# Interleaving four emission threads of a retention and RG-LRU layer: a list scheduler on simulated time in place of fixed weights

## The chip, the cores and the metric

The kernel runs on the 8 cores of one Trainium2 chip. Each core takes one of the 8 batch entries and runs the same program on its own data; the cores exchange nothing. The metric is the device time of the slowest core, in microseconds (us). Lower is better.

## The reference

One layer on x of shape (8, 8192, 1024), float32. For each batch entry:

```
h = layer_norm(x)
q, k, v, g_ret, x_lru, g_lru, m_ret, m_lru = split(h @ w_in)      # 512,512,1024,1024,1024,1024,1024,1024
ret = chunk_retention(rotary(q), rotary(k), v)                    # 4 heads, state carried along the sequence
ret = head_group_norm(ret)
ret_branch = (silu(g_ret) * ret) @ w_ret_proj
hl  = rg_lru(causal_conv4(x_lru))                                 # gated linear recurrence along the sequence
lru_branch = (silu(g_lru) * hl) @ w_lru_proj
merged = sigmoid(m_ret + b0) * ret_branch + sigmoid(m_lru + b1) * lru_branch
out = layer_norm(alpha * h + merged @ w_out)
```

The two recurrences (the retention state and the RG-LRU carry) run along the sequence, so the kernel walks through the sequence in order.

## The kernel before

The sequence of 8192 is cut into 16 macro tiles `m` of 512 rows, each of 4 subtiles `s` of 128 rows. The weights are 20 units of 1 MB in bf16. They are streamed for every macro tile through a ring of 4 SBUF slots (`ring`): a slot comes free when the last matmul of its unit has been emitted (`done`), and `prefetch` then issues the load of the next unit in the order in which the units are first used. The first macro tile loads float32 weights through the POOL queue and writes them back as bf16 (`wscr`); all later ones load from there through the SP queue.

The work of one macro tile is written as six Python generators ("threads"). A thread emits some instructions, then yields. What it emits goes to five in-order instruction lists (PE, ACT, DVE, POOL, SP); the waits are derived from the tiles read and written. So the order in which the threads are resumed is the order of the instructions on every engine, and nothing else sets it.

- A: layer norm of x (DVE, POOL), 8 transposes per subtile (PE, `pb<-identf,hA`), copy to `hT` (ACT). 6 steps per subtile.
- B: q, k, v projections (units 0 to 3, 16 groups of 8 matmuls, `pb<-ring,hT`); rotary on DVE and POOL for q and k (`rA`, `rB`, `qkr`, `kdec`), copies on ACT for v.
- C: retention, two passes of two heads. A pass has 4 subtiles of 9 steps each (transpose, `qkT` copy on ACT, small matmuls, mask `sTm` on DVE, small matmuls, state update on DVE, statistics on DVE, four tiny POOL operations ending in `gnm`, `xhat` on ACT) and then 4 gate columns `cl` of 4 steps (8 matmuls and 4 transposes on PE, two activations into `rA` and `rB`, one DVE operation, one POOL product into `retT`).
- D: RG-LRU in 4 pairs of columns, the two of a pair in lockstep: 32 matmuls in all, 6 convolution operations on DVE, `xcb` and 4 small matmuls, activations, two scans on DVE, POOL products into `lruT`. 13 yields per pair.
- E: the merge, 8 columns `c` with a weight unit each: four groups of 8 matmuls (gate `MR`, gate `ML`, `PR` from `retT`, `PL` from `lruT`), two tanh on ACT, two DVE operations, one POOL sum into `mrg`. 6 steps per column.
- F: the output projection (16 matmuls per subtile, `pb<-ring,mrg`), residual and layer norm (DVE, POOL), store.

After a start with A, B and then C, D, A of the first tiles, the loop over `m` has two phases. Phase 1 runs B(m+1) with F(m-1). Phase 2 runs E(m), C(m+1), D(m+1) and A(m+2). Each thread draws its PSUM banks from a small pool: E and A share banks 5 to 7, C has 0 and 1, D has 2 to 4. `interleave` resumes the threads in turn, each as many times per round as its weight says: B 2 and F 1; E 1, C 2, D 1 and A 1. With 48 steps of E, 104 of C and 52 of D, these three end within a few rounds of one another.

Of the kernel before, what the change touches and what calls it, by code (L numbers as in the profile page):

```python
# [22 lines left out]
ENGS = ("pe", "act", "dve", "pool", "sp")  # L23
# [7 lines left out]
class Sched:  # L31
    def __init__(self, nc, stack, dry=False):
        self.nc = nc
        self.stack = stack
        self.dry = dry
        self.sem = {}
        if not dry:
            for e in ENGS:
                self.sem["E_" + e] = stack.enter_context(nc.semaphore("E_" + e))
        self.cnt = {e: 0 for e in ENGS}  # L40
        self.dcnt = {}
        self.waited = {e: {} for e in ENGS}
        self.lastw = {}
        self.readers = {}
        self.ops = {e: [] for e in ENGS}

    def dsem(self, name):
        if name not in self.dcnt:
            if not self.dry:
                self.sem[name] = self.stack.enter_context(self.nc.semaphore(name))  # L50
            self.dcnt[name] = 0
        return name

    def _deps(self, eng, reads, writes):
        deps = {}

        def add(rec):
            s, v, src = rec
            if src == eng and eng == "pe":
                return  # L60
            if deps.get(s, 0) < v:
                deps[s] = v
        for k in reads:
            if k in self.lastw:
                add(self.lastw[k])
        for k in writes:
            if k in self.lastw:
                add(self.lastw[k])
            for s, (v, src) in self.readers.get(k, {}).items():
                add((s, v, src))  # L70
        waits = []
        for s, v in deps.items():
            if self.waited[eng].get(s, 0) >= v:
                continue
            self.waited[eng][s] = v
            waits.append((s, v))
        return waits
# [11 lines left out]
            self.lastw[k] = rec  # L89
            self.readers[k] = {}  # L90

    def op(self, eng, fn, reads=(), writes=(), inc=True):
        waits = self._deps(eng, reads, writes)
        if inc:
            self.cnt[eng] += 1
            v = self.cnt[eng]
        else:
            v = self.cnt[eng] + 1
        self._record(("E_" + eng, v, eng), reads, writes)
        self.ops[eng].append((waits, fn, ("E_" + eng, 1) if inc else None))  # L100

    def dma(self, q, dsem, out, in_, reads=(), writes=(), **kw):
        self.dsem(dsem)
        waits = self._deps(q, reads, writes)
        self.dcnt[dsem] += 16
        v = self.dcnt[dsem]
        self._record((dsem, v, "dma:" + dsem), reads, writes)
        self.ops[q].append((waits, lambda e, o=out, i=in_: e.dma_start(out=o, in_=i, **kw), (dsem, 16)))

# [98 lines left out]
def interleave(gens_w):  # L208
    gens = [[g, w, True] for g, w in gens_w]
    while any(a for _, _, a in gens):  # L210
        for ent in gens:
            if not ent[2]:
                continue
            for _ in range(ent[1]):
                try:
                    next(ent[0])
                except StopIteration:
                    ent[2] = False
                    break


def interleave_bg(gens_w, bg_w):
# [34 lines left out]
def build_program(n_macro=NM):  # L257
    nc = bass.Bass("TRN2", target_bir_lowering=False)
    x_d = nc.dram_tensor("x", [SEQ, D], F32, kind="ExternalInput").ap()
    wpack_d = nc.dram_tensor("wpack", [NU, 128, 4096], F32, kind="ExternalInput").ap()  # L260
# [8 lines left out]
    wscr_d = nc.dram_tensor("wscr", [NU, 128, 4096], BF16, kind="Internal").ap()  # L269
# [5 lines left out]
    with contextlib.ExitStack() as st:  # L275
        def T(name, shape, dt):
            return st.enter_context(nc.sbuf_tensor(name, shape, dt))
# [13 lines left out]
        ring = [T("ring%d" % i, [128, 4096], BF16) for i in range(RING)]  # L291
# [44 lines left out]
        def PK(i):  # L336
            return "pb%d" % i

        def emit_all(S, seq, record):
            um = {"resident": {}, "nissued": 0, "free": list(range(RING))}  # L340

            def issue_unit(mu):
                m, u = mu
                slot = um["free"].pop(0)
                um["nissued"] += 1
                um["resident"][mu] = slot
                rk = ("ring", slot)
                if m == 0:
                    S.dma("pool", "wc%d" % slot, ring[slot][:], wpack_d[u], writes=[rk], max_dma_last_dim=4096)
                if m == 0:  # L350
                    S.dma("act", "ws%d" % slot, wscr_d[u], ring[slot][:], reads=[rk], writes=[("wscr", u)])
                else:
                    S.dma("sp", "wr%d" % slot, ring[slot][:], wscr_d[u], reads=[("wscr", u)], writes=[rk])

            def prefetch():
                if seq is None:
# [161 lines left out]
            def Cthread(m, pool):  # L518
                for hp in range(2):
                    yield from Cpass(m, hp, pool)  # L520
# [162 lines left out]
            def Ethread(m, pool):  # L683
                hTm = hT[m % 3]
                for c in range(8):
                    u = 10 + c
                    slot = use(m, u)
                    rk = ("ring", slot)
                    ei = 0
                    bMR, bML, bPR, bPL = pool.get(), pool.get(), pool.get(), pool.get()  # L690
                    for kc in range(8):
                        S.op("pe", f_mm(pb[bMR][:], slab(slot, 0, kc), hTm[:, kc, :], kc == 0, kc == 7),
                             reads=hT_all(m, kc) + [rk], writes=[PK(bMR)], inc=(kc == 7))
                    yield
                    for kc in range(8):
                        S.op("pe", f_mm(pb[bML][:], slab(slot, 1, kc), hTm[:, kc, :], kc == 0, kc == 7),
                             reads=hT_all(m, kc) + [rk], writes=[PK(bML)], inc=(kc == 7))
                    S.op("act", f_act(tr_[ei][:], pb[bMR][:], AF.Tanh, bias=dq[:, Q_HBM0, c:c + 1], scale=0.5), reads=[PK(bMR), "dq2"], writes=[("tr", ei)])
                    yield
                    for kc in range(8):  # L700
                        S.op("pe", f_mm(pb[bPR][:], slab(slot, 2, kc), retT[m % 2][:, kc, :], kc == 0, kc == 7),
                             reads=[("retT", m % 2, kc), rk], writes=[PK(bPR)], inc=(kc == 7))
                    S.op("act", f_act(tl_[ei][:], pb[bML][:], AF.Tanh, bias=dq[:, Q_HBM1, c:c + 1], scale=0.5), reads=[PK(bML), "dq3"], writes=[("tl", ei)])
                    yield
                    for kc in range(8):
                        S.op("pe", f_mm(pb[bPL][:], slab(slot, 3, kc), lruT[m % 2][:, kc, :], kc == 0, kc == 7),
                             reads=[("lruT", m % 2, kc), rk], writes=[PK(bPL)], inc=(kc == 7))
                    done(m, u)
                    S.op("dve", f_stt(tr_[ei][:], tr_[ei][:], 1.0, pb[bPR][:], ALU.add, ALU.mult), reads=[("tr", ei), PK(bPR)], writes=[("tr", ei)])
                    yield  # L710
                    S.op("dve", f_stt(tl_[ei][:], tl_[ei][:], 1.0, pb[bPL][:], ALU.add, ALU.mult), reads=[("tl", ei), PK(bPL)], writes=[("tl", ei)])
                    yield
                    S.op("pool", f_tt(mrg[:, c, :], tr_[ei][:], tl_[ei][:], ALU.add), reads=[("tr", ei), ("tl", ei)], writes=[("mrg", c)])
                    yield
# [40 lines left out]

            run_gen(Athread(0, BankPool(S, [6, 7])))
            run_gen(Bthread(0, BankPool(S, [4, 5, 6, 7])))
            th = [(Cthread(0, BankPool(S, [0, 1])), 2), (Dthread(0, BankPool(S, [2, 3, 4])), 1)]
            if n_macro > 1:
                th.append((Athread(1, BankPool(S, [5])), 1))  # L760
            interleave(th)
            for m in range(n_macro):
                th = []
                if m + 1 < n_macro:
                    th.append((Bthread(m + 1, BankPool(S, [4, 5, 6, 7])), 2))
                if m >= 1:
                    th.append((Fthread(m - 1, BankPool(S, [0, 1, 2, 3])), 1))
                interleave(th)
                pEA = BankPool(S, [5, 6, 7])
                th = [(Ethread(m, pEA), 1)]  # L770
                if m + 1 < n_macro:
                    th.append((Cthread(m + 1, BankPool(S, [0, 1])), 2))
                    th.append((Dthread(m + 1, BankPool(S, [2, 3, 4])), 1))
                if m + 2 < n_macro:
                    th.append((Athread(m + 2, pEA), 1))
                interleave(th)
            run_gen(Fthread(n_macro - 1, BankPool(S, [0, 1, 2, 3])))
            S.wait_all("pool", [("obuf", 0), ("obuf", 1)] + [("hscr", n_macro - 1, s) for s in range(NS)])
            S.wait_all("sp", [("ring", i) for i in range(RING)] + [("hA", 0), "rot"])
# [4 lines left out]
        S = Sched(nc, st)  # L784
# [97 lines left out]
```

How the kernel before makes its waits and increments, by code:

```python
        def run(eng_name, e):  # L117
            for waits, fn, inc in me.ops[eng_name]:
                for s, v in waits:
                    e.wait_ge(me.sem[s], v)
                if fn is None:
                    continue
                inst = fn(e)
                if inc is not None:
                    inst.then_inc(me.sem[inc[0]], inc[1])
```

## Time and profile before

| what | value |
|---|---|
| median of 3 runs | 3760.41 us (3750.33 to 3769.54) |
| profiled execution | 3755.02 us, of which the span of the slowest core is 3753.5 us |
| PE busy | 2876.0 us, 77% of the span |
| DVE, POOL, ACT busy | 58%, 41%, 40% |
| mean granted TensorE clock, by core | 0.884 to 0.890 |

The span reaches from the first to the last instruction; the profiled execution's own time is 1.5 us longer. "Busy" counts time in which an instruction of the engine ran; PE's matmuls are pipelined, so a busy PE is not a PE at its peak. "Idle before" is the time an engine stood still just before an instruction, put down to what ended it.

### The profile page before, as it was taken

The numbers are of one execution on the slowest core, as the hardware profiler recorded it, in microseconds if no ns is written. First come the engines' busy times: TensorE is split into PE (matmuls) and PEld (weight loads), VectorE is DVE, ScalarE is ACT, GpSimd is POOL, SyncE is SP. The second block draws the span as 40 slices with busy tenths as digits, with TensorE's granted clock in tenths as the row PEclk, the third lists the DMA queues.
The fourth block names the chain that finished last, engine by engine and source line by source line (L and its number), as shares of the span: only waits on it lengthen the run. The fifth ranks groups of instructions, "written<-read, shape, count | busy, mean of one in ns | idle before, by whom it ended". The sixth has DMA issues, their size and how long they took to land.

```text
span 3753.5 us, 46662 instructions; the slowest of 8 cores (3739.4 to 3753.5 us)
## 1 busy us (share of the span) xinstructions
PE 2876.0 (77%) x13056; PEld 1327.5 (35%) x13056; DVE 2191.3 (58%) x3601; ACT 1506.1 (40%) x2370; POOL 1547.6 (41%) x2141
## 2 busy tenths in 40 slices
PE   1456667878878888887878888787878878888876
PEld 1222333334333333433333333333333333333332
DVE  2352545666565666656566665656666565666454
ACT  0242432535435353543525344353535435353541
POOL 1233334453443445434344534434454343445332
PEclk9778888898988898998988989988899988899998
DMA  7514445243342534424253433425333242534233
GB/s 186 135 58 114 128 112 189 103 142 141 114 165 105 182 109 141 146 104 163 107 182 113 143 134 111 165 105 182 107 143 145 106 166 104 182 113 141 101 110 145
DMA packets 97500, 501.47 MB, mean 134 GB/s; under 512 B 10208, under 2 KB 10336, under 8 KB 56288
## 3 DMA queue, kind: packets, MB, share of 16 engines
q1 hardware_dynamic: 65376, 389.43, 29.6%
q0 software_dynamic: 28992, 88.09, 8.1%
q10 hardware_dynamic: 2880, 20.97, 1.4%
q8 instruction: 111, 1.82, 0.2%
q14 instruction: 141, 1.16, 0.1%
HBM read 431.35 MB, written 88.08 MB: 138 GB/s over the span
## 4 chain that ended last, share of the span: by engine, by line
PE 36%; DVE 23%; issue 13%; POOL 10%; DMA 9%; ACT 8%; DVEq 1%; ACTq 0%; SPq 0%; POOLq 0%
PE pb L180 34%; DVE xc L162 5%; DMA ring<-wpack 4%; DVE obuf L162 2%; ACT ta L154 2%; POOL grs L158 2%; POOL rA L158 2%; DMA obuf<-x 2%; DVE ti L670 2%; DVE gst L571 2%; DVE S L162 2%; DVE hA L162 2%; POOL kdec L158 1%; ACT L154 1%; PE pb L184 1%
## 5 line engine op out<-in xcount | busy, mean ns | idle before, releaser
L180 PE MATMUL pb<-hT,ring 128*128 128x512 bf16 x5120 | 1309.8, 410 | 103.2 <-DVE rA L162 88.1
L180 PEld LDWEIGHTS pb<-hT,ring 128*128 128x128 bf16 x5120 | 525.8, 104 | 739.5 <-issue 284.5
L180 PE MATMUL pb<-ring,hT 128*128 128x512 bf16 x2048 | 521.9, 412 | 149.8 <-DVE rB L158 132.5
L154 ACT ACTIVATE xhat<-pb,gnm,grs 128x256 f32<-128x256 f32 x256 | 130.7, 562 | 622.7 <-POOL gnm L167 599.7
L180 PEld LDWEIGHTS pb<-ring,hT 128*128 128x128 bf16 x2048 | 208.9, 104 | 448.0 <-issue 252.8
L180 PE MATMUL pb<-xcb,rgw_sb 128*128 128x512 bf16 x256 | 131.9, 519 | 285.7 <-DVE xcb L172 144.1
L158 POOL TENSOR_TENSOR retT<-rB,rA 128x512 bf16<-128x512 f32 x128 | 204.6, 1598 | 354.1 <-DVE rA L162 354.0
L162 DVE SCALAR_TENSOR_TENSOR xc<-xl,vecs_sb,xc 128x512 f32<-128x512 f32 x384 | 294.7, 781 | 29.4 <-ACT xc L154 1.8
L176 ACT CAST qkr<-rA 128x512 bf16<-128x512 f32 x64 | 39.6, 619 | 647.0 <-POOL rA L158 587.2
L180 PE MATMUL pb<-retT,ring 128*128 128x512 bf16 x1024 | 268.1, 409 | 0.0
L670 DVE TENSOR_TENSOR_SCAN ti<-av,carry,ta 128x512 f32<-128x512 f32 x128 | 250.9, 1999 | 15.9 <-POOL ta L158 15.9
L180 PE MATMUL pb<-lruT,ring 128*128 128x512 bf16 x1024 | 241.9, 379 | 0.0
L180 PE MATMUL pb<-ring,mrg 128*128 128x512 bf16 x1024 | 230.9, 379 | 4.4 <-DVE rA L162 2.8
L158 POOL TENSOR_TENSOR grs<-gmv,small_sb 128x2 f32<-128x2 f32 x128 | 26.2, 204 | 504.9 <-DVE gmv L573 460.4
L158 POOL TENSOR_TENSOR mrg<-tr,tl 128x512 bf16<-128x512 f32 x128 | 163.0, 1273 | 148.6 <-DVE tl L162 144.0
L158 DVE TENSOR_TENSOR sTm<-pb,maskT_sb 128x256 bf16<-128x256 f32 x128 | 53.8, 420 | 282.8 <-PE pb L180 282.8
L158 DVE TENSOR_TENSOR rA<-pb,rot_sb 128x512 f32<-128x512 f32 x128 | 88.5, 691 | 209.2 <-POOL qkr L158 74.1
L184 PE MATMUL pb<-identf,hA 128*128 128x128 f32 x512 | 89.3, 311 | 152.2 <-DVE hA L162 114.3
L162 DVE SCALAR_TENSOR_TENSOR rA<-rA,pb 128x512 f32<-128x512 f32 x128 | 87.3, 682 | 191.5 <-ACT rA L154 188.4
L162 DVE SCALAR_TENSOR_TENSOR ti<-ti,xc 128x512 f32<-128x512 f32 x128 | 88.6, 692 | 186.7 <-ACT ti L154 186.7
L154 ACT ACT_TABLE_LOAD x129 | 165.5, 1283 | 58.9 <-DMA vecs_sb<-vecs 22.9
L158 POOL TENSOR_TENSOR ta<-ta,ti 128x512 f32<-128x512 f32 x128 | 169.6, 1346 | 36.9 <-DVE ta L162 36.5
(84 smaller groups left out, 4719.7 us busy)
## 6 DMA issues: line engine op xcount, KB each, us to landing
ring<-wscr SPq DMA_DIRECT2D x300, 1024.0 KB, 5.6
obuf<-x SPq DMA_DIRECT2D x64, 512.0 KB, 5.8
hscr<-hA POOLq DMA_DIRECT2D x64, 512.0 KB, 5.9
hA<-hscr SPq DMA_DIRECT2D x64, 512.0 KB, 4.0
out<-obuf POOLq DMA_DIRECT2D x64, 512.0 KB, 3.4
ring<-wpack POOLq DMA_DIRECT2D x20, 1024.0 KB, 10.3
wscr<-ring ACTq DMA_DIRECT2D x20, 1024.0 KB, 4.2
rot_sb<-rot SPq DMA_DIRECT2D x16, 256.0 KB, 5.6
```

What stands on the lines that cost most here:

```text
L154: return lambda e: e.activation(out, in_, func, **kw)
L158: return lambda e: e.tensor_tensor(out, a, b, op)
L162: return lambda e: e.scalar_tensor_tensor(out, a, sc, b, op0, op1)
L176: return lambda e: e.copy(out, in_)
L180: return lambda e: e.matmul(out, lhsT, rhs, start=start, stop=stop)
L184: return lambda e: e.transpose(out, in_, ident)
L571: S.op("dve", lambda e, hl=hl, bO=bO: e.bn_stats(gs_[:, hl * 6:(hl + 1) * 6], pb[bO][:, hl * 256:(hl + 1) * 256]), reads=[PK(bO)], writes= ...
L670: S.op("dve", lambda e, c=c, di=di: e.tensor_tensor_scan(ti[di][:], av[di][:], ta[di][:], carry[:, c:c + 1], ALU.mult, ALU.add), reads=[(" ...
```

## The change

Every emitted operation is now also booked in a model of time: its engine's free time, the finish of what it depends on plus 0.2 us, and a flat price by engine (PE 0.25 us per matmul or transpose, ACT 0.65, DVE 0.6, POOL 0.9; a DMA lands 4.0 us after its start, weight loads 7.0 or 12.0). `schedule` resumes the thread whose last step finished earliest by the model. It takes the place of `interleave` in the start and in both phases; every thread starts a phase at time 0. E draws its four PSUM banks one by one, each just before its group of matmuls, and no longer four at once. No instruction is added or removed.

```diff
+    COST = {"pe": 0.25, "act": 0.65, "dve": 0.6, "pool": 0.9, "sp": 0.1}
...
+    def op(self, eng, fn, reads=(), writes=(), inc=True, cost=None):
...
+        c = self.COST[eng] if cost is None else cost
+        start = max(self.eng_free[eng], self.dep_fin + (0.0 if eng == "pe" else 0.2))
+        fin = start + c
+        self.eng_free[eng] = fin
+        self.fin[("E_" + eng, v)] = max(fin, self.fin.get(("E_" + eng, v), 0.0))
+        if fin > self.step_fin:
+            self.step_fin = fin
...
+        lat = kw.pop("lat", 4.0)
+        start = max(self.eng_free[q], self.dep_fin + 0.2)
+        self.eng_free[q] = start + 0.1
+        self.fin[(dsem, v)] = start + lat
...
+def schedule(S, gens):
+    ready = [0.0 for _ in gens]
+    alive = [True for _ in gens]
...
+    while any(alive):
+        i = min((k for k in range(len(gens)) if alive[k]), key=lambda k: ready[k])
+        S.step_fin = ready[i]
+        try:
+            next(gens[i])
+            ready[i] = S.step_fin
+        except StopIteration:
+            alive[i] = False
...
-                    bMR, bML, bPR, bPL = pool.get(), pool.get(), pool.get(), pool.get()
+                    bMR = pool.get()
...
-                    th.append((Bthread(m + 1, BankPool(S, [4, 5, 6, 7])), 2))
+                    th.append(Bthread(m + 1, BankPool(S, [4, 5, 6, 7])))
...
-                    th.append((Fthread(m - 1, BankPool(S, [0, 1, 2, 3])), 1))
-                interleave(th)
+                    th.append(Fthread(m - 1, BankPool(S, [0, 1, 2, 3])))
+                schedule(S, th)
...
-                th = [(Ethread(m, pEA), 1)]
+                th = [Ethread(m, pEA)]
...
-                    th.append((Cthread(m + 1, BankPool(S, [0, 1])), 2))
-                    th.append((Dthread(m + 1, BankPool(S, [2, 3, 4])), 1))
+                    th.append(Cthread(m + 1, BankPool(S, [0, 1])))
+                    th.append(Dthread(m + 1, BankPool(S, [2, 3, 4])))
...
-                    th.append((Athread(m + 2, pEA), 1))
-                interleave(th)
+                    th.append(Athread(m + 2, pEA))
+                schedule(S, th)
```

## Rows read from the trace of the kernel before

**Rows 1.** The page's parts 1 and 2: busy time by engine, granted clock in 40 slices.

```profile
PE 2876.0 (77%) x13056; PEld 1327.5 (35%) x13056; DVE 2191.3 (58%) x3601; ACT 1506.1 (40%) x2370; POOL 1547.6 (41%) x2141
PEclk9778888898988898998988989988899988899998
```

**Rows 2.** The timeline of SP: loads of the rotary table, one at each start of phase 1.

```profile
578.62 0.52 SPq L108 DMA_DIRECT2D rot_sb<-rot  x1
...
3421.19 0.36 SPq L108 DMA_DIRECT2D rot_sb<-rot  x1
```

**Rows 3.** Busy time by stretch of one period (us, count); then clock, DMA share, GB/s.

```profile
1668.00:1725.00 57.00, 48.14 (x203) 20.89 (x202) 35.16 (x54) 8.24 (x14) 30.63 (x40) 0.89 0.54 190
...
1840.00:1888.00 48.00, 37.16 (x176) 17.62 (x175) 29.36 (x51) 25.66 (x40) 23.47 (x31) 0.94 0.24 88
...
1725.00:1888.00 163.00, 129.79 (x617) 62.28 (x616) 102.75 (x171) 86.00 (x134) 66.41 (x94) 0.90 0.32 117
```

**Rows 4.** PE's waits in phase 2 (1725 to 1888): total us, times, longest.

```profile
PE pb L180 <- DVE xcb L172: 8.6, 4, 3.3
PE pb L180 <- ACT qkT L176: 6.5, 3, 3.4
PE pb L180 <- ACT ta L154: 4.9, 4, 1.4
PE pb L180 <- DVE rA L162: 4.5, 2, 2.7
PE pb L184 <- DVE hA L162: 3.0, 1, 3.0
...
PE pb L180 <- DVE tgl L162: 2.2, 6, 0.6
```

**Rows 5.** Groups of instructions by line and form: busy us, mean ns of one, idle before.

```profile
L670 DVE TENSOR_TENSOR_SCAN ti<-av,carry,ta 128x512 f32<-128x512 f32 x128 | 250.9, 1999 | 15.9 <-POOL ta L158 15.9
L573 DVE BATCH_NORM_AGGREGATE gmv<-gst 128x2 f32<-128x6 f32 x256 | 46.5, 182 | 31.2 <-DVE gst L571 10.2
L158 DVE TENSOR_TENSOR rA<-pb,rot_sb 128x512 f32<-128x512 f32 x128 | 88.5, 691 | 209.2 <-POOL qkr L158 74.1 <-DMA rot_sb<-rot 63.5 <-POOL kdec L158 40.0
L158 POOL TENSOR_TENSOR kdec<-rA,small_sb 128x512 bf16<-128x512 f32 x64 | 88.0, 1376 | 10.6 <-POOL rA L158 3.7
L154 ACT ACT_TABLE_LOAD x129 | 165.5, 1283 | 58.9 <-DMA vecs_sb<-vecs 22.9 <-DMA ring<-wpack 20.3 <-PE pb L180 11.0
L154 ACT ACTIVATE xhat<-pb,gnm,grs 128x256 f32<-128x256 f32 x256 | 130.7, 562 | 622.7 <-POOL gnm L167 599.7 <-DMA ring<-wpack 15.3 <-POOL xl L172 7.7
```

**Rows 6.** The timeline of one subtile of C in the start, all engines.

```profile
256.64 0.62 ACT L176 COPY qkT<-pb 128x512 bf16<-128x512 bf16 x1
...
257.88 0.42 DVE L158 TENSOR_TENSOR sTm<-pb,maskT_sb 128x256 bf16<-128x256 f32 x1 [0.30 <-PE pb L180]
...
259.05 0.42 PE L180 MATMUL pb<-Sb,qkT 128*128 128x256 bf16 x1
...
261.50 0.19 POOL L158 TENSOR_TENSOR grs<-gmv,small_sb 128x2 f32<-128x2 f32 x1 [8.15 <-DVE gmv L573]
...
264.00 1.02 ACT L154 ACTIVATE xhat<-pb,gnm,grs 128x256 f32<-128x256 f32 x2 [1.05 <-POOL gnm L167]
264.91 0.58 ACT L176 COPY qkT<-pb 128x512 bf16<-128x512 bf16 x1
```

**Rows 7.** The timelines of ACT and PE at the end of a phase 2: gate columns of C.

```profile
1654.77 0.60 ACT L154 ACTIVATE rA<-pb 128x512 f32<-128x512 f32 x1 [3.45 <-PE pb L180]
...
1668.56 0.60 ACT L154 ACTIVATE rA<-pb 128x512 f32<-128x512 f32 x1 [3.11 <-PE pb L180]
...
1656.67 1.89 PE L180 MATMUL pb<-hT,ring 128*128 128x512 bf16 x8
1658.40 0.60 PE L184 MATMUL pb<-identf,xhat 128*128 128x128 f32 x4
...
1665.79 2.56 PE L180 MATMUL pb<-hT,ring 128*128 128x512 bf16 x8 [2.72 <-DVE rA L162]
```

More of the change, by code:

```diff
@@ L45, in __init__ @@
         self.ops = {e: [] for e in ENGS}
+        self.eng_free = {e: 0.0 for e in ENGS}
+        self.fin = {}
+        self.step_fin = 0.0
+        self.dep_fin = 0.0
     def dsem(self, name):
@@ L55, in _deps @@
         deps = {}
+        self.dep_fin = 0.0
         def add(rec):
             s, v, src = rec
+            f = self.fin.get((s, v), 0.0)
+            if f > self.dep_fin:
+                self.dep_fin = f
             if src == eng and eng == "pe":
@@ L90, in _record @@
             self.readers[k] = {}
-    def op(self, eng, fn, reads=(), writes=(), inc=True):
+    COST = {"pe": 0.25, "act": 0.65, "dve": 0.6, "pool": 0.9, "sp": 0.1}
+    def op(self, eng, fn, reads=(), writes=(), inc=True, cost=None):
         waits = self._deps(eng, reads, writes)
@@ L219, in interleave @@
                     break
+def schedule(S, gens):
+    ready = [0.0 for _ in gens]
+    alive = [True for _ in gens]
+    base = max(S.eng_free.values()) if False else 0.0
+    while any(alive):
[6 more added lines that the diff above has]
+            alive[i] = False
 def interleave_bg(gens_w, bg_w):
@@ L348, in issue_unit @@
                 if m == 0:
-                    S.dma("pool", "wc%d" % slot, ring[slot][:], wpack_d[u], writes=[rk], max_dma_last_dim=4096)
+                    S.dma("pool", "wc%d" % slot, ring[slot][:], wpack_d[u], writes=[rk], max_dma_last_dim=4096, lat=12.0)
                 if m == 0:
@@ L352, in issue_unit @@
                 else:
-                    S.dma("sp", "wr%d" % slot, ring[slot][:], wscr_d[u], reads=[("wscr", u)], writes=[rk])
+                    S.dma("sp", "wr%d" % slot, ring[slot][:], wscr_d[u], reads=[("wscr", u)], writes=[rk], lat=7.0)
             def prefetch():
@@ L694, in Ethread @@
                     yield
+                    bML = pool.get()
                     for kc in range(8):
@@ L699, in Ethread @@
                     yield
+                    bPR = pool.get()
                     for kc in range(8):
@@ L704, in Ethread @@
                     yield
+                    bPL = pool.get()
                     for kc in range(8):
@@ L757, in emit_all @@
             run_gen(Bthread(0, BankPool(S, [4, 5, 6, 7])))
-            th = [(Cthread(0, BankPool(S, [0, 1])), 2), (Dthread(0, BankPool(S, [2, 3, 4])), 1)]
+            th = [Cthread(0, BankPool(S, [0, 1])), Dthread(0, BankPool(S, [2, 3, 4]))]
             if n_macro > 1:
-                th.append((Athread(1, BankPool(S, [5])), 1))
-            interleave(th)
+                th.append(Athread(1, BankPool(S, [5])))
+            schedule(S, th)
             for m in range(n_macro):
@@ L764, in emit_all @@
                 if m + 1 < n_macro:
-                    th.append((Bthread(m + 1, BankPool(S, [4, 5, 6, 7])), 2))
+                    th.append(Bthread(m + 1, BankPool(S, [4, 5, 6, 7])))
                 if m >= 1:
-                    th.append((Fthread(m - 1, BankPool(S, [0, 1, 2, 3])), 1))
-                interleave(th)
+                    th.append(Fthread(m - 1, BankPool(S, [0, 1, 2, 3])))
+                schedule(S, th)
                 pEA = BankPool(S, [5, 6, 7])
-                th = [(Ethread(m, pEA), 1)]
+                th = [Ethread(m, pEA)]
                 if m + 1 < n_macro:
-                    th.append((Cthread(m + 1, BankPool(S, [0, 1])), 2))
-                    th.append((Dthread(m + 1, BankPool(S, [2, 3, 4])), 1))
+                    th.append(Cthread(m + 1, BankPool(S, [0, 1])))
+                    th.append(Dthread(m + 1, BankPool(S, [2, 3, 4])))
                 if m + 2 < n_macro:
-                    th.append((Athread(m + 2, pEA), 1))
-                interleave(th)
+                    th.append(Athread(m + 2, pEA))
+                schedule(S, th)
             run_gen(Fthread(n_macro - 1, BankPool(S, [0, 1, 2, 3])))
```

## The prediction

> **What bounds the kernel now.** I read the page's busy shares first, then the rhythm, then the two phases, then PE's waits. PE is the busiest engine, 77% of the span, at a granted clock mostly of 0.8 to 0.9 [rows 1]; no other engine passes 58%. The loads of the rotary table mark the periods: from 578.62 to 3421.19 there are 13, so 218.7 us each [rows 2]; 13 of these are 76% of the span, and what is won or lost per period is the result. Of one period, phase 1 (B and F) takes 57 us with PE busy 48.1, phase 2 (E, C, D, A) 163 us with PE busy 129.8 [rows 3]. So PE stands still 9 us in phase 1 and 33 us in phase 2. PE's six largest waits that bear on this come to 29.7 of those 33: on D's `xcb`, on C's `qkT`, on D's first tanh `ta`, on C's gate column (`rA`), on A's `hA` and on `tgl` [rows 4]. They are waits of an in-order engine for a matmul emitted too early. That is what a better order could win: 42 us per period at the very most.
>
> **What the change adds and moves.** It adds and removes no instruction, so the whole effect is order. The order follows from the prices in the diff, and I worked it out from those.
>
> First each thread alone, by the model. C, one subtile: transposes 1.0, `qkT` 0.85, four matmuls 1.0, mask 0.8, four matmuls 1.0, state 1.2, copy and statistics 3.4, four POOL operations 4.4, `xhat` 1.5: 15.2 us. One gate column: PE 3.0, ACT 1.5, DVE 0.8, POOL 1.1: 6.4. A pass is 4 x 15.2 + 4 x 6.4 = 86, both passes 172 us. D, one pair in lockstep: 4 + 4 + 4.8 + 2.6 + 3.1 + 2.7 in front, 1.5 + 1.4 + 2 + 1.4 + 3.8 behind: 31.3, four pairs 125 us. E, one column: four groups at 2.0, then 0.8 and 1.1: 9.9, eight columns 79 us. A: about 35 us.
>
> `schedule` shares the engines among them by who is ready first. It knows nothing of how much each has left. The weights did: with E 1, C 2, D 1 all three ended together. Now the thread with the longest chain ends last. Following the list step by step through the first four columns of E, and then coarsely: a column of E takes 16 to 18 us instead of 9.9, since each group queues behind a block of C or D; A is through at 75, C's first pass at 115, E's last column at about 144, D at 153. At 144 C has finished its first pass and one subtile of the second. Three subtiles and four gate columns of C are then emitted alone; the model gives them up to about 208.
>
> On the chip, the durations are others but the order stands. The real C is faster than its price: from one `qkT` to the next 264.91 - 256.64 = 8.3 us [rows 6], mostly because the tiny operations are cheap (`gmv` 0.18 us [rows 5] against 0.6). A gate column takes (1668.56 - 1654.77) / 3 = 4.6 us [rows 7]. So the lone tail takes 3 x 8.3 + 4 x 4.6 = 43 us. PE's work in it is 4 x (1.89 + 0.60) for the columns [rows 7] and at most 2.2 us for the small matmuls of a subtile, from 257.26, where `qkT` ends, to 259.47 [rows 6]: 10 + 6 = 16 us. PE idles 27 us there. Nothing fills it: B of the next phase is emitted behind it.
>
> The part before the tail gets PE's other 130 - 16 = 114 us. Here the order should help. C, priced too dear, is emitted late, so PE finds `qkT` ready, and that wait goes (6.5). Between D's convolution and its small matmuls the model puts about 7 us of other PE work, so I halve the `xcb` wait (8.6 to 4.3). Kept are `ta` 4.9 (a matmul of the pair needs the bank that this tanh reads), `tgl` 2.2, `hA` 3.0 [rows 4]. That is 14 us of stalls: 114 + 14 = 128. The bounds: 114 with no stall at all, and 114 + 33 = 147 with all that phase 2 has now.
>
> Phase 2 is then 128 + 43 = 171 instead of 163, +8 us; the bounds are 157 and 190.
>
> Phase 1: by the model F's subtile and a q subtile of B both take some 6 to 7 us, so they go one to one, and F is through when q is; before, it lasted into v. The k subtiles then stand alone, and `rA` is one buffer: DVE's 0.69 us, two POOL operations and `kdec`'s 1.38 us [rows 5] follow one another per subtile, more than the 1.89 us of its matmuls. DVE's own work is 35 of the 57 us in either order [rows 3]. I take +2 us; the bounds are -9 (all PE idling gone) and +10 (k's chain quite uncovered, an estimate of 2.5 us more for each of four subtiles).
>
> E's banks drawn one by one cost nothing: it has three banks and four groups, in the same rotation, and the bank it reuses is the one whose tanh was emitted two steps before; cover gone, that is a wait like `ta`'s, 1.2 us per column, 10 us per period, inside the upper bound.
>
> The sum: 15 phases 2 with C in them x 8 = 120, 14 phases 1 with B and F x 2 = 28, the first C, D, A stage, which has the same lone C, +8: 156 us. On the profiled execution's 3755 us that gives 3911; the median of the runs shown is 5 us above that execution, which changes nothing. I say 3910.
>
> **A rule beside it.** Behind a wait of 2.72 us, eight matmuls took 2.56 us, against 1.89 a little earlier [rows 7]; at the lower clock level for part of them, that is what they would take. The tail has a gap like that before nearly every column, so the next phase starts slow: 0.67 us for each eight, and for three such groups 2 us per period. The Trainium skill, "TensorE: Matmul & The Clock Gate", section "HAM oscillation — how this bites in real kernels", says that gaps in PE's work drop its clock to half and that the matmuls behind them pay; the row agrees. By that rule the sum would be 15 x 2 = 30 us more, 3940.
>
> **The rivals.**
> (a) Faster. The part before the tail is dense enough to run with nearly no stall and at a better clock. In the last 48 us of a phase 2 the clock was 0.94, against 0.90 over the whole of it [rows 3]; 114 x 0.90 / 0.94 = 109. With 8 us of stalls and a tail of 40 that is 157, -6 per phase 2, and phase 1 at -1: 15 x -6 - 14 = -104, 3650. It decides from the point where the first part stays under 163 - 43 = 120 us. For it: half the stalls are waits that the model does see coming. Against it: the same DVE work, 102.8 us in phase 2 [rows 3], most of it squeezed into the first part, which leaves DVE at over 70% with wrong prices.
> (b) Much slower. Flat prices misplace the dear operations: a scan is 2.0 us, priced 0.6; a table load 1.28 us, priced nothing [rows 5]. D's true chain is longer than its price, and what is emitted behind a scan on DVE, or behind a table load on ACT, waits. If the first part keeps all 33 us of stalls it takes 147: phase 2 is 190, +27, and with phase 1 at +4, 15 x 27 + 14 x 4 = 461, 4215; half of that is 3985. For it: ACT already stands 600 us before `xhat` for POOL's `gnm` [rows 5]. Against it: DVE's prices add up to about its true work. The Trainium skill, "PSUM — Partial Sum Buffer", section "Engine vs sequencer instructions", calls the queues of ACT, DVE and POOL strictly first in, first out, which is this mechanism; the 600 us agree.
> (c) The change does not do what it says: E is held back further than I followed (weight loads, POOL behind C's tiny operations), the threads end together after all, and the period stays within 1 us: 3745 to 3770.
>
> **How the numbers follow.** A measurement of this kernel can tell about 0.5% from no change, some 19 us. My forecast, slower by 40 to 270 us, has 0.57; (b) beyond that 0.14; (a) 0.21; (c) 0.08. Slower by over 0.5% is 0.71, faster 0.21, within it 0.08. The range for 8 in 10 goes from 3690, which takes in about half of (a), to 4060, which leaves out two thirds of (b). The forecast's own range is 3795 to 4030.
>
> **What the profile will show.** If right: periods of 225 to 235 us between loads of the rotary table; E's `mrg` products end some 40 us before C's last `retT`; in that stretch PE is busy under half of the time and waits on `qkT` and on C's gate column, while in the first 120 to 130 us PE is over 85% busy; `xcb` waits are fewer. Wrong, and faster, if `mrg` and `retT` end together, or if the first part takes under 120 us. Wrong, and slower still, if PE's waits in the first part are those of now.

## The result, and the profile after

The changed kernel takes 4022.41 us (median of 10 runs), the kernel before 3759.39 us in the same sessions. The ratio is 1.0695 with a 95% interval of 1.0662 to 1.0728: slower. One profiled execution of the changed kernel took 4010.55 us with a span of 4008.5 us, against 3755.02 and 3753.5 before. Executions in which one die ran at a lower clock are left out of the ratios and of the experiments' times; `list_phase1` has one execution without that and `pace` none, so they have no ratio, and the periods of `pace` are read from cores of the other die.

PE's work is the same, its share is less. The page's part 1 of the changed kernel, to be read against [rows 1]:

```profile
PE 2868.4 (72%) x13056; PEld 1321.9 (33%) x13056; DVE 2204.9 (55%) x3601; ACT 1514.4 (38%) x2370; POOL 1574.3 (39%) x2141
```

The timeline of SP in the changed kernel, loads of the rotary table as in [rows 2]; the columns are start and duration:

```profile
604.21 0.38 SPq L129 DMA_DIRECT2D rot_sb<-rot  x1
...
3666.81 0.38 SPq L129 DMA_DIRECT2D rot_sb<-rot  x1
```

Thirteen periods lie between them: (3666.81 - 604.21) / 13 = 235.6 us each, against 218.7. The three parts of the difference: 13 x 16.9 = 220 us in the periods, 604.2 - 578.6 = 25.6 in the start, and 9.4 behind the last load (4008.5 - 3666.8 against 3753.5 - 3421.2). They make up the 255 us between the spans.

One period by stretch, in the columns of [rows 3]: phase 1, then phase 2 until E's last matmul, then the rest of phase 2.

```profile
2030.80:2091.40 60.60, 46.77 (x196) 19.41 (x195) 35.14 (x53) 7.66 (x14) 26.19 (x35) 0.89 0.48 178
2091.40:2224.30 132.90, 112.52 (x539) 53.60 (x538) 87.08 (x141) 78.23 (x120) 58.25 (x77) 0.94 0.37 135
2224.30:2263.70 39.40, 18.21 (x87) 9.01 (x86) 14.57 (x30) 8.69 (x16) 13.49 (x20) 0.70 0.07 27
```

The reader is to see a dense stretch, PE 85% busy, and behind it 39.4 us in which no engine is busy half of the time. That is the lone C. Its pace on PE, from the same period (PE's timeline, the matmuls on `qkT` and the gate columns):

```profile
2236.46 0.37 PE L201 MATMUL pb<-qkT 128*128 128x128 bf16 x2 [5.98 <-ACT qkT L197]
...
2244.17 0.37 PE L201 MATMUL pb<-qkT 128*128 128x128 bf16 x2 [5.22 <-ACT qkT L197]
...
2246.02 3.10 PE L201 MATMUL pb<-hT,ring 128*128 128x512 bf16 x8
...
2257.62 1.89 PE L201 MATMUL pb<-hT,ring 128*128 128x512 bf16 x8 [1.37 <-DVE rA L183]
...
2261.32 1.89 PE L201 MATMUL pb<-hT,ring 128*128 128x512 bf16 x8 [1.37 <-DVE rA L183]
...
2263.48 1.89 PE L201 MATMUL pb<-ring,hT 128*128 128x512 bf16 x8
```

PE waits 6.0 and 5.2 us for `qkT` in two of the three subtiles (in the first, 0.9 for `qkT` and 3.0 for `sTm`), then 1.4 us before each of the last two columns. The last of these lines is B of the next phase.

To see all periods and not one, I took the start of phase 1 from each rotary load and the start of phase 2 from the first load of x behind it, in SP's timeline, and averaged over the 13 periods:

```
                       period   phase 1   phase 2
before                 218.7     54.1      164.6
changed                235.6     61.1      174.4
```

So phase 1 lost 7.0 us and phase 2 lost 9.8. (The prediction put the border a little later and had 57 and 163, of one period of 220 us.) Each row of the tables below is made in this way, from the slowest core. Cores of one execution differ by 1 to 2 us in phase 2: 164.5 to 165.5 before, 173.4 to 174.7 in the changed kernel.

### The profile page after: what moved, and what is told of

Its sections match the earlier page's. It is cut to its first block, busy times and chain, and to the rows that moved or that the text cites. A ratio compares the mean times of both kernels' runs of the same rounds, so it can differ in the third digit from the quotient of the medians.

```text
span 4008.5 us, 46965 instructions; the slowest of 8 cores (3987.1 to 4008.5 us)
## 1 busy us (share of the span) xinstructions
PE 2868.4 (72%) x13056; PEld 1321.9 (33%) x13056; DVE 2204.9 (55%) x3601; ACT 1514.4 (38%) x2370; POOL 1574.3 (39%) x2141
## 4 chain that ended last, share of the span: by engine, by line
PE 33%; DVE 23%; issue 14%; ACT 13%; DMA 9%; POOL 7%; DVEq 1%; ACTq 0%; SPq 0%; POOLq 0%
PE pb L201 31%; DVE obuf L183 5%; DMA ring<-wpack 3%; ACT L175 3%; DVE xc L183 2%; DMA obuf<-x 2%; DVE hA L183 2%; PE pb L205 2%; POOL grs L179 2%; ACT ta L175 2%; DVE rB L179 2%; DVE ti L705 1%; DMA hA<-hscr 1%; DVE rA L183 1%; DVE Sb L193 1%
## 5 line engine op out<-in xcount | busy, mean ns | idle before, releaser
L201 PE MATMUL pb<-hT,ring 128*128 128x512 bf16 x5120 | 1249.9, 401 | 111.0 <-DVE rA L183 84.2
L201 PEld LDWEIGHTS pb<-hT,ring 128*128 128x128 bf16 x5120 | 516.7, 102 | 749.8 <-issue 249.9
L179 POOL TENSOR_TENSOR mrg<-tr,tl 128x512 bf16<-128x512 f32 x128 | 185.9, 1452 | 398.7 <-DVE tl L183 397.2
L179 POOL TENSOR_TENSOR retT<-rB,rA 128x512 bf16<-128x512 f32 x128 | 180.7, 1411 | 292.0 <-DVE rA L183 234.5
L201 PE MATMUL pb<-lruT,ring 128*128 128x512 bf16 x1024 | 253.6, 392 | 22.3 <-ACT tr L175 16.6
L201 PE MATMUL pb<-qkT 128*128 128x128 bf16 x256 | 41.2, 252 | 277.9 <-ACT qkT L197 277.9
L188 POOL TENSOR_SCALAR lrs<-lmv 128x1 f32<-128x1 f32 x128 | 52.2, 408 | 468.2 <-DVE lmv L485 324.3
L705 DVE TENSOR_TENSOR_SCAN ti<-av,carry,ta 128x512 f32<-128x512 f32 x128 | 215.5, 1724 | 29.9 <-POOL ta L179 29.9
L179 POOL TENSOR_TENSOR grs<-gmv,small_sb 128x2 f32<-128x2 f32 x128 | 38.9, 304 | 461.6 <-DVE gmv L608 461.2
L483 DVE BATCH_NORM_STATS2 lst<-obuf 128x6 f32<-128x512 f32 x64 | 44.1, 688 | 245.5 <-DMA obuf<-x 245.5
L175 ACT ACT_TABLE_LOAD x129 | 165.5, 1283 | 25.0 <-DMA vecs_sb<-vecs 22.3
## 6 DMA issues: line engine op xcount, KB each, us to landing
ring<-wpack POOLq DMA_DIRECT2D x20, 1024.0 KB, 10.3
```

The lines of the kernel that those rows point to most:

```text
L175: return lambda e: e.activation(out, in_, func, **kw)
L179: return lambda e: e.tensor_tensor(out, a, b, op)
L188: return lambda e: e.tensor_scalar(out, a, s1, None, op0)
L201: return lambda e: e.matmul(out, lhsT, rhs, start=start, stop=stop)
L483: S.op("dve", lambda e, xt=xt: e.bn_stats(lst[:, 0:6], xt[:, 0:512]), reads=[xk], writes=["lst0"])
L705: S.op("dve", lambda e, c=c, di=di: e.tensor_tensor_scan(ti[di][:], av[di][:], ta[di][:], carry[:, c:c + 1], ALU.mult, ALU.add), reads=[(" ...
```

## Experiments: where the loss lies

The first four take the change apart by place. In `list_phase1` the list orders B and F alone; in `list_phase2` it orders the start and phase 2 alone; `banks_only` keeps all weights and has E draw its banks one by one. The edit, shown for the first, puts the old calls back:

```diff
-                th = [Ethread(m, pEA)]
+                th = [(Ethread(m, pEA), 1)]
...
-                schedule(S, th)
+                interleave(th)
```

> The list scheduler in phase 1 (B with F) alone; the start and phase 2 go by the weights, E draws its banks one by one. Tail theory (a thread that is left alone at the end of a phase runs its chain uncovered): phase 1 goes from 56 to about 61 us because F is through with q and the k subtiles stand alone, so 14 x 5 = 70 us over the kernel before, about 3830. Price theory (all of the loss comes from dear operations with flat prices in phase 2): no change, 3760.

> The list scheduler in the start and in phase 2, the weights in phase 1. Tail theory: phase 2 is some 9 us longer in each of 15 periods, the start some 25: about 3920. Price theory: nearly the whole loss, 4020. If phase 1 hides part of what phase 2 leaves, less than 3900.

> The weights everywhere, E draws its four banks one by one. Both theories: no change, 3760 within 20. If the late draw lets A take a bank that E then waits for, up to 10 us per period, 3900.

`k_first` is the changed kernel with one line edited:

```diff
-                for u in range(4):
+                for u in (1, 0, 2, 3):
```

> The changed kernel, but B projects k before q, so that F runs beside the k subtiles, whose chain through one rA buffer is the longest, and q stands alone. Tail theory: phase 1 gives back about 4 of its 61 us, 14 x 4 = 56, so about 3965. Price theory: no change, 4020.

Measured, with the ratio to the kernel before:

```
                   time us   ratio (95%)                phase 1   phase 2   start until
before             3759                                  54.1      164.6       579
list_phase1        3866      (one run)                   61.2      164.8       589
list_phase2        3931      1.0454 (1.0434 to 1.0475)   54.6      174.9       604
banks_only         3760      1.0004 (0.9987 to 1.0021)   54.0      164.7       581
k_first            3950      1.0504 (1.0483 to 1.0525)   55.5      174.8       619
```

The two phases lose independently: the list in one leaves the other where it was, and 7.1 + 10.3 = 17.4 us is about the 16.9 of the whole change. The lazy banks cost nothing, as forecast. The tail theory's 70 us for phase 1 came out as about 105, and its 3920 for the rest as 3931. That the loss is all in phase 2, as the price theory had it, is refuted.

**Phase 1** is explained by `k_first` for the most part: with F beside k and not beside q, phase 1 falls from 61.1 to 55.5 us, 5.6 of the 7.0 lost. The profile of the changed kernel shows why; in the timeline of DVE and POOL F's last operation on DVE (the first line) lies in the first k subtile, and the other three stand alone:

```profile
2067.22 1.48 DVE L183 SCALAR_TENSOR_TENSOR obuf<-obuf,lrs,lnob 128x1024 f32<-128x1024 f32 x1 [0.18 <-DVE obuf L183]
...
2071.16 0.69 DVE L179 TENSOR_TENSOR rA<-pb,rot_sb 128x512 f32<-128x512 f32 x1 [2.46 <-POOL kdec L179]
...
2074.11 1.04 POOL L179 TENSOR_TENSOR kdec<-rA,small_sb 128x512 bf16<-128x512 f32 x1
2075.32 0.69 DVE L179 TENSOR_TENSOR rA<-pb,rot_sb 128x512 f32<-128x512 f32 x1 [2.81 <-POOL kdec L179]
...
2078.28 1.04 POOL L179 TENSOR_TENSOR kdec<-rA,small_sb 128x512 bf16<-128x512 f32 x1
2079.50 0.69 DVE L179 TENSOR_TENSOR rA<-pb,rot_sb 128x512 f32<-128x512 f32 x1 [2.82 <-POOL kdec L179]
```

There is one `rA`, so each k subtile waits for the `kdec` of the one before: 4.17 us per subtile, in which one bank comes free for PE, enough for eight matmuls (1.89 us at the higher clock level), and DVE idles for 2.8. The chain is there before the change too, with F's operations beside more of it. PE's waits on the rotary, in a phase 1 of before (1668 to 1725) and in this one:

```profile
PE pb L180 <- DVE rB L158: 8.9, 3, 3.4
...
PE pb L201 <- DVE rB L179: 13.0, 5, 5.9
```

Over the 13 periods PE's idle time in phase 1 rose from 7.9 to 14.6 us, nearly the whole loss of 7.0.

## Experiments: why phase 2 loses

My theory was the lone C at the end. Its rival was the flat prices. The next runs change one, the other, or both. `pace` lets E's 48 steps come no sooner than a fixed distance of model time apart, so that E no longer runs ahead:

```diff
-            ready[i] = S.step_fin
+            count[i] += 1
+            ready[i] = max(S.step_fin, base + count[i] * pace[i])
```

`true_prices` looks the price up by engine and written tile, near the means of the trace of before. Operations that write the same tile share a price: DVE's two into `ti`, of which the scan takes 2.00 us and the other 0.69, cost 1.35 each. A table load still has no price.

```diff
-        c = self.COST[eng] if cost is None else cost
+        c = self.price(eng, reads, writes) if cost is None else cost
...
+    PRICE = {("dve", "ti"): 1.35, ("dve", "gmv"): 0.2, ("pool", "grs"): 0.45, ("pool", "gnm"): 0.3,
...
```

> The changed kernel, the model's flat prices replaced by prices near the traced durations, operation by operation (scan 1.35, tiny POOL operations 0.3 to 0.45, A's layer norm operations 1.28, a matmul of 512 columns 0.22, and so on). By that model E ends even earlier, 63 us before C, because nothing holds it back. Tail theory: the lone stretch at the end of phase 2 stays, phase 2 between 170 and 180 us and phase 1 at 61: 3980 to 4060. Price theory: phase 2 returns to 165 or less, 3860 or less.

> The changed kernel with its flat prices, but E's 48 steps in phase 2 may not come sooner than 3.4 us of model time apart, so that E ends at 163 of 190 and not at 148 of 198. Tail theory: the lone stretch shrinks by about a half, phase 2 goes from 174 to about 166, 15 x 8 = 120 less: 3900. Price theory: no change, 4020.

> Both: the traced prices, and E's steps at least 3.2 us apart, so that by the model D, E and C end at 144, 151 and 165. Tail theory: no lone stretch, phase 2 between 155 and 165 us; with phase 1 still at 61, 3760 to 3880. Price theory: as with the prices alone, no better than that run.

`c_prices` looks up only `sTm`, `S32`, `Sb`, `gst`, `gmv` on DVE and `grs`, `gnm` on POOL, all of C, and leaves the rest flat.

> The changed kernel with traced prices for C's cheap operations alone (mask, state, statistics, the four tiny POOL operations); all else flat. In the model E then ends at 147 and C at 178, where flat prices gave 147 and 198. If C's price is what the flat prices have wrong, phase 2 goes from 174 to about 170, as with all prices traced, and the time to 3950. If it is the dear operations (scan, layer norm, table loads), phase 2 stays at 174, 4015.

> The run before, and E's steps at least 3.4 us of model time apart, so that E ends at 160 and C at 170. If C's price and the lone stretch are the two causes, phase 2 comes to 164 to 166 and the time to about 3880. If the dear operations matter, holding E back gains as little as with flat prices: phase 2 at 172 to 174, 4000.

Measured phase 2, mean of 13 periods; phase 1 was 61 to 62 us in all of them but the last row. "Held back" is 3.4 us of model time between E's steps, with all prices 3.2:

```
                                    E free to run     E held back     gain of holding back
flat prices (as changed)               174.4             173.9              0.5
C's cheap operations traced            171.3             167.2              4.1
all prices traced                      169.6             164.1              5.5
the weights of before                  164.6
```

(173.9 is the mean of two cores, 173.2 and 174.6; against the 173.4 to 174.7 of the changed kernel's cores its gain of 0.5 is none. The times: `true_prices` 3961 us, ratio 1.0545 (1.0521 to 1.0569); `pace_true` 3877, 1.0305 (1.0274 to 1.0336); `c_prices` 3986, 1.0620 (1.0596 to 1.0644); `c_prices_pace` 3924, 1.0450 (1.0433 to 1.0468).)

The run `pace` struck my theory hardest: I had expected 166 us. It did shorten the lone stretch. One period of it, phase 1, phase 2 until 1.7 us behind E's last matmul, and the rest:

```profile
2037.20:2098.50 61.30, 47.08 (x196) 19.51 (x195) 35.16 (x53) 7.61 (x14) 26.17 (x35) 0.92 0.49 176
2098.50:2247.00 148.50, 118.38 (x566) 56.28 (x564) 98.58 (x160) 80.30 (x124) 63.57 (x86) 0.92 0.34 122
2247.00:2270.40 23.40, 14.57 (x58) 6.81 (x59) 4.84 (x12) 6.65 (x12) 7.47 (x11) 0.78 0.10 41
```

PE's idle time in the lone stretch fell from 39.4 - 18.2 = 21.2 us to 23.4 - 14.6 = 8.8 (10.3 if the cut is made at E's last matmul, as above). But in the stretch ahead of it, it rose from 132.9 - 112.5 = 20.4 to 148.5 - 118.4 = 30.1 (28.6 with that cut). Most of the idling had moved. PE's largest waits in that first stretch of `pace` are on C's chain, on its gate column and on A:

```profile
PE pb L201 <- ACT qkT L197: 7.4, 3, 3.9
PE pb L201 <- DVE sTm L179: 4.7, 2, 4.4
PE pb L201 <- DVE rA L183: 4.2, 1, 4.2
PE pb L205 <- DVE hA L183: 4.1, 2, 3.5
```

With traced prices the picture turns round. One phase 2 of `true_prices`, until 1.7 us behind E's last matmul and from there on:

```profile
2058.40:2163.00 104.60, 95.56 (x471) 45.74 (x470) 71.21 (x117) 61.02 (x95) 44.92 (x61) 0.97 0.45 152
2163.00:2230.00 67.00, 35.65 (x155) 16.63 (x153) 28.72 (x55) 25.26 (x41) 26.11 (x37) 0.69 0.13 46
```

The first stretch is the densest of all, PE busy for 95.6 of 104.6 us, and the stretch without E is longer than ever, 67 us, with PE busy for 35.7. It is 4.8 us per period better than the flat prices all the same. Holding E back then pays. One phase 2 of `pace_true`, of which 14 us lie behind E's last matmul:

```profile
2259.90:2423.20 163.30, 125.61 (x610) 61.53 (x622) 101.68 (x171) 86.82 (x136) 70.49 (x97) 0.93 0.32 116
```

PE's idle time ahead of E's last matmul and behind it, mean of the 13 periods, with the length of the stretch behind it in brackets (good to 1 or 2 us, by the spread of the cores):

```
                                    E free to run          E held back
flat prices (as changed)            21.2 + 22.0 (40.7)     30.0 + 9.8 (24.6)
C's cheap operations traced         27.1 + 12.2 (28.1)     31.7 + 3.9 (13.2)
all prices traced                    7.7 + 32.7 (67.7)     31.2 + 4.5 (14.4)
the weights of before               28.5 +  4.5 (12.1)
```

The change took 7.3 us of idling out of the part with E and put 17.5 behind it: 10.2 us, about the 9.8 that phase 2 lost. So the loss is idle time of PE: what the order saved ahead of E's end was less than what C, left alone, added behind it. `pace` has 3 us less idling than the changed kernel and its phase is no shorter; PE's busy time grew by 2 to 4 us, which was not taken apart. Prices and holding back, each alone, give back 4.8 or 0.5 of the 9.8 us, both together 10.3. C's cheap operations carry the larger part of the prices: with them alone, and E held back, 7.2 comes back. The two are not cleanly apart: traced prices of C alone shorten the lone stretch from 40.7 to 28.1 us with E free, and `pace` still left 24.6, where the other two runs with E held back have 13 to 14. Flat prices with E held back until C's end were not run, so it is not shown that flat prices cost anything beyond the lone end that they leave. What the last 3.1 us belong to (the scan, the layer norm, ACT's prices, the price of a matmul or the 3.2 for 3.4) was not taken apart.

**A version that was to beat both.** `pace_true_w1` is `pace_true` with phase 1 by the old weights; `best_kfirst` has the weights in the start and in the first phase 2 too, and k before q; `before_kfirst` is the kernel before with k before q. The call of phase 2 in the first two, as in `pace_true`:

```diff
-                schedule(S, th)
+                schedule(S, th, (3.2, 0, 0, 0))
```

> As the run before, with phase 1 (B and F) by the old weights 2 and 1. Phase 1 returns to 54 us, 14 x 7 = 98 less than that run: 3660 to 3780, so it may beat the kernel before. If phase 1 hides part of phase 2's stalls, less is gained than 98.

> Weights in the start, in the first phase 2 and in phase 1; in the other phases 2 traced prices with E held back; B projects k before q. The start returns to 579 us, phase 2 is at 164, and k first may take 0 to 2 us off phase 1's 54: 3710 to 3755, faster than the kernel before by 0 to 1.3%. If the late start that the list gave was hiding something, about 3765.

> The kernel before with k projected before q, nothing else. F ends inside v in either order, so k first should change phase 1 by -2 to +1 us: 3730 to 3770. It tells what part of the run before is due to k first alone.

```
                   time us   ratio (95%)                phase 1   phase 2   start until
pace_true_w1       3770      1.0036 (1.0020 to 1.0052)   54.0      163.9       613
best_kfirst        3759      1.0005 (0.9989 to 1.0021)   53.9      164.9       583
before_kfirst      3762      1.0020 (1.0003 to 1.0037)   53.4      164.6       589
```

None beats the kernel before. With phase 1, the start and the first phase 2 by the weights, and with traced prices and E held back in the others, the list is level with the weights (163.9 and 164.9 us in phase 2 against 164.6), and the expected gain of 0 to 1.3% did not come. The list's start, 613 us instead of 583, is the one loss left in `pace_true_w1`; which wait there makes it was not looked into. k first does nothing to the weights, which already spread F over q and k and into v.

## Why the prediction was right, and what was off

**Direction and mechanism.** The forecast was 3911 for the profiled execution, with 3795 to 4030 as its range; it took 4010.55, near the upper end. The emission order followed is the one in the trace: E's last matmuls end at 2224.3, C has three subtiles and four columns left, and PE has little else to do. The lone stretch was put at 43 us with 16 us of PE's work; it measured 39.4 with 18.2. A subtile took 2244.17 - 2236.46 = 7.7 us (8.3 forecast from [rows 6]), a column 2261.32 - 2257.62 = 3.7 (4.6 forecast from [rows 7]).

**The first stretch** was put at 128 us, 114 of work and 14 of stalls; it measured 132.9, with 112.5 and 20.4. The total is near, the parts are not. PE's waits there:

```profile
PE pb L201 <- ACT qkT L197: 4.3, 1, 4.3
PE pb L201 <- ACT tr L175: 4.0, 2, 2.7
PE pb L205 <- DVE tr L183: 3.9, 1, 3.9
PE pb L205 <- DVE hA L183: 3.4, 3, 2.0
...
PE pb L201 <- ACT ta L175: 1.0, 2, 0.5
PE pb L201 <- DVE tgl L183: 0.9, 2, 0.6
PE pb L201 <- DVE xcb L193: 0.8, 1, 0.8
```

D's three waits, which I kept at 11.4 us (4.9, 4.3 and 2.2), fell to 2.7: the list does what it is for. In their place came waits on E's tanh and its DVE operation (`tr`), 7.9 us, which that phase 2 of before does not have, and one on `qkT`, which I had called gone, of 4.3. The waits on `tr` are for a bank whose last reader is E's tanh or the operation behind it: the cover that the prediction saw going with E's banks, left out of its sum and held in its bound at 10 us.

**Phase 2** was to lose 8 us per period and lost 9.8. That the sizes are so near is in part luck, since two misses cancel: over the 13 periods the order saved 7.3 us of stalls ahead of E's end, not the 19 forecast (33 to 14), and added 17.5 us of idling behind it, not 27. And the reason given, that PE's idling in the lone stretch is the loss, is incomplete: `pace` took over half of that idling away and the phase stayed as long. Prices had a share (4.8 us with E free) that I put into rival (b) alone.

**The term that was mis-sized is phase 1.** "I take +2 us; the bounds are -9 and +10": it measured +7.0, 14 x 5 = 70 us of the 99 that the sum of 156 fell short of 255. I had seen the chain (`rA` as one buffer, `kdec` behind it) and F leaving with q, and the upper bound even had its price: 2.5 us more for each of four subtiles, where it measured 4.17 - 1.89 = 2.3, or 9 us for four. What failed is the +2 itself, which takes most of that chain as covered: the prediction gives no row for what would cover it, and the same paragraph says that k stands alone.

**The start.** The first C, D, A stage was given +8 us. PE's first matmul of B behind it began at 307.3 us before and at 326.7 in the changed kernel, 19.4 later; this is the second term that fell short. The other 6.2 of the 25.6 us came in the phase 1 and phase 2 behind it, where 8 was forecast, and the 9.4 behind the last load compare with 10.

**Rival (a)** was to decide at a first stretch under 120 us. Its premise on the clock held, 0.94 against 0.90, but with stalls of 20 us the stretch took 133.

**The rule on the clock.** The granted clock was 0.70 in the lone stretch, so a part of it ran at the lower of the two levels, 1.2 GHz, and the first eight matmuls of a gate column took 3.10 us, against 1.89 later. The forecast's 2 us per period for the next phase did not come: its first eight took 1.89 us, although PE had waited before the two columns ahead of them, 1.4 us each. The Trainium skill, "TensorE: Matmul & The Clock Gate", section "HAM oscillation — how this bites in real kernels", has the matmuls behind a gap pay; the trace agrees inside the stretch, where PE waits anyway, and shows no cost behind it.

## What to carry to other kernels

A list scheduler that resumes whoever is ready first lets the shortest chain run ahead and leaves the longest one alone; weights that make the threads end together already hold the knowledge of remaining work that it lacks. Its prices matter for the cheap operations too: with one price per engine, halving the lone end moved most of the stalls elsewhere; with traced prices for C's cheap operations as well, 7.2 of the 9.8 us came back. Before replacing an order, price the chain of each thread through its single buffers, operation by operation, and ask what runs beside it in the new order.

## What the runs showed of the hardware that was not expected

The same scan of 128x512 takes 1.25 to 3.43 us, depending on the order: its median was 2190 ns in the kernel before and is 1284 ns in the changed one. The group of the scan by tile, before and after (minimum, median, maximum in ns):

```profile
L670 DVE TENSOR_TENSOR_SCAN ti<-av,carry,ta x128: 1250/2190/3432, 184.8 to 3632.5; 128x512 f32<-128x512 f32 x128
...
L705 DVE TENSOR_TENSOR_SCAN ti<-av,carry,ta x128: 1250/1284/3348, 181.0 to 3850.6; 128x512 f32<-128x512 f32 x128
```

What sets it apart is what POOL is doing when the scan begins. In the two traces 91 and 61 scans took over 1.35 us, and each of them began while a 128x512 product on POOL had 0.38 us or more to go; of the 37 and 67 short ones, none had more than 0.11 us of one ahead. Those with one product in the way took the rest of that product and 1.08 to 1.09 us more. Two pairs in the changed kernel:

```profile
2121.51 2.79 POOL L179 TENSOR_TENSOR ta<-ta,ti 128x512 f32<-128x512 f32 x2 [0.66 <-DVE ta L183]
2123.18 3.38 DVE L705 TENSOR_TENSOR_SCAN ti<-av,carry,ta 128x512 f32<-128x512 f32 x2 [1.22 <-POOL ta L179]
...
2193.54 3.42 DVE L705 TENSOR_TENSOR_SCAN ti<-av,carry,ta 128x512 f32<-128x512 f32 x2
2193.77 2.12 POOL L179 TENSOR_TENSOR retT<-rB,rA 128x512 bf16<-128x512 f32 x1 [0.27 <-DVE rA L183]
```

In the first pair POOL's products end at 2124.30, 1.12 us into the first scan, which takes 2.21 us; the second takes 1.25. In the second pair the first scan was there before the product: it takes 1.28 us, and the product takes 2.12, where its usual time without a scan is 1.27. The second scan then begins beside that product and takes 2.23. The Trainium skill, "SBUF — State Buffer", section "Who interferes with whom", says that a DVE instruction with two SBUF inputs contends with a GpSimd instruction that reads SBUF, over a port pair that they share as an exclusive lock; the scan reads two tiles, and the traces agree. No run varied this alone. It does not explain the loss: the scans took 250.9 us in all before [rows 5] and 215.5 in the changed kernel.
